# Broadcasting the gate maxima by a matrix multiplication instead of a round trip through DRAM

### What is the reference?

```python
def mlstm_chunk(carry, q, k, v, ig, lf):
    C, n, m = carry
    b = jnp.cumsum(lf, axis=-1)
    logD = b[..., :, None] - b[..., None, :] + ig[..., None, :]
    logD = jnp.where(causal, logD, -jnp.inf)
    inter = b + m[..., None]
    m_t = jnp.maximum(inter, jnp.max(logD, axis=-1))
    Dmat = jnp.exp(logD - m_t[..., None])
    w_inter = jnp.exp(inter - m_t)
    s = jnp.einsum('nhtk,nhsk->nhts', q, k) * Dmat
    ...
```

### What was edited?

The negation into `nmm`, the two transfers, their three semaphores and the DRAM tensor go. VectorE makes a negative 4x4 identity and multiplies it with the maxima, so that `nmx` holds, on each of 4 partitions, a block of 4x512 in which only that partition's head is not zero. In `k_side` PE multiplies ones, over 4 partitions, with one head's 512 columns of `nmx`; the product in `aux[:, 1]` is the negated maxima in all 128 partitions. VectorE and ScalarE read it from there.

```diff
-        nmb = at("nmb", [P, NH, SEQ], 5 * XB + 4096)
+        nmx = at("nmx", [NH, NH, SEQ], 5 * XB + 4096)
...
-        nmm = at("nmm", [NH, SEQ], G0 + 14464)
+        ni4 = sb("ni4", [NH, NH])
...
-                    a = A(wq[:, c * P:(c + 1) * P], nmb[:, h, c * P:(c + 1) * P], ACT.Exp, bias=mpb[:, c, h:h + 1])
+                    a = A(wq[:, c * P:(c + 1) * P], aux[:, 1, c * P:(c + 1) * P], ACT.Exp, bias=mpb[:, c, h:h + 1])
...
                 STT(g3[64:64 + NH, :], bcum[:, :], -1.0, mmax[:, :], ALU.mult, ALU.subtract)
-                TS(nmm[:, :], mmax[:, :], -1.0, None, ALU.mult).then_inc(s_nmm, 1)
+                TS(ni4[:, :], ident[0:NH, 0:NH], -1.0, None, ALU.mult)
                 last = mmax[:, :].rearrange("h (c t) -> h c t", c=NC)[:, :, P - 1]
                 dve.drain()
                 TT(bcum[:, 0:NC], mrun[:, 0:NC], last, ALU.subtract)
+                TT(nmx[:, :, :], mmax[:, :].unsqueeze(1).broadcast_to([NH, NH, SEQ]),
+                   ni4[:, :].unsqueeze(2).broadcast_to([NH, NH, SEQ]), ALU.mult)
                 dve.drain()
...
-                    dve.wait_ge(s_nmb, 16)
...
-                    o = STT(d_arg[:, s], nmb[:, h, s], gcol[:, c, h:h + 1], maskmin[:, :], ALU.add, ALU.min)
+                    o = STT(d_arg[:, s], aux[:, 1, s], gcol[:, c, h:h + 1], maskmin[:, :], ALU.add, ALU.min)
...
-            pool.wait_ge(s_nmm, 1)
-            pool.dma_start(maxima, nmm[:, :]).then_inc(s_nmd, 16)
-            pool.wait_ge(s_nmd, 16)
-            pool.dma_start(nmb[:, :, :], maxima.unsqueeze(0).broadcast_to([P, NH, SEQ])).then_inc(s_nmb, 16)
...
                     MM(aux[:, 0, s], ftmp[h % 2][:, s], qT[:, h, s], start=True, stop=True)
+                MM(aux[:, 1, :], ones[0:NH, :], nmx[:, h, :], start=True, stop=True)
                 transposes(At(B_K + h), At(S_K + h))
```

More of the change, by code:

```diff
@@ L234, in hybrid_layer @@
         scratch = nc.dram_tensor("scratch", (NB, ROW), F32).ap()
-        maxima = nc.dram_tensor("maxima", (NH, SEQ), F32).ap()
         s_x = [sem(f"x_loaded{k}") for k in range(KT // 2)]
@@ L272, in hybrid_layer @@
         s_grow = sem("gate_rows")
-        s_nmm = sem("maxima_negated")
-        s_nmd = sem("maxima_written")
-        s_nmb = sem("maxima_loaded")
         s_gcd = sem("gate_columns_done")
```

### Where does the old version spend its time?

One profiled execution on the slowest core, in us unless ns is written; L12 is line 12 of the kernel. 1 busy time (PEld: TensorE's weight loads), 2 busy tenths in 40 slices (PEclk: granted clock), 3 DMA queues, 4 the chain that ended last, 5 costly groups with the idle time before them and its releaser, 6 DMA issues.

```text
span 931.2 us, 19618 instructions
## 1 busy us (share of the span) xinstructions
PE 907.6 (97%) x7424; PEld 899.8 (97%) x7424; DVE 524.5 (56%) x801; ACT 365.8 (39%) x550; POOL 135.4 (15%) x182
## 2 busy tenths in 40 slices
PE   7999999999999999999999999999999999999993
PEld 6999999999999999999999999999999999999993
DVE  7874555552784444433335777777777777332334
ACT  5663333543873223322223344444444444222230
POOL 1843000002451111000006600000000000000002
PEclk9999999999999999999999999999999999999997
DMA  5414233224782221342234222222222223323222
GB/s 183 124 66 151 92 113 128 79 70 161 256 287 91 89 68 68 117 156 90 90 106 103 90 91 90 90 90 90 90 90 92 91 92 99 97 83 103 83 62 92
DMA packets 30184, 100.16 MB, mean 108 GB/s; under 512 B 4524, under 2 KB 6604, under 8 KB 29896
## 3 DMA queue, kind: packets, MB, share of 16 engines
q1 hardware_dynamic: 28528, 93.46, 30.4%
q0 software_dynamic: 1328, 5.72, 2.3%
q10 hardware_dynamic: 296, 0.55, 0.2%
HBM read 92.37 MB, written 7.35 MB: 107 GB/s over the span
## 4 chain that ended last, share of the span: by engine, by line
PE 89%; DVE 4%; POOLq 3%; issue 2%; DMA 1%; POOL 0%; DVEq 0%; ACT 0%; ACTq 0%
PE out L1293 83%; PE aux L1293 2%; PE trp L1293 2%; POOLq L1270 2%; DVE xl L784 1%; POOLq L1268 1%; PE trp L1322 1%; DVE wlo L742 1%; DVE y L1154 1%; DMA gains<-in_gains 0%; PE aux L1427 0%; DVE ftmp L1150 0%; DMA cwb<-in_conv_wb 0%; DVE mmax L820 0%; POOL out_conv_old L1254 0%
## 5 line engine op out<-in xcount | busy, mean ns | idle before, releaser
L742 DVE TENSOR_TENSOR wlo<-raw,whi 128x1024 fp32r<-128x1024 f32 (+1 forms) x149 | 189.7, 1273 | 227.3 <-ACT whi L412 227.0
L412 ACT ACTIVATE whi<-raw 128x1024 fp32r<-128x1024 f32 (+1 forms) x149 | 156.3, 1049 | 266.0 <-PE out L1293 264.3
L1293 PE MATMUL out<-xh,whi 128*128 128x260 f32 x864 | 178.7, 288 | 1.2 <-DVE wlo L742 1.2
L1293 PE MATMUL out<-xh,wlo 128*128 128x260 f32 x864 | 173.9, 283 | 0.0
L1293 PE MATMUL out<-xl,whi 128*128 128x260 f32 x864 | 173.7, 282 | 0.0
L1293 PE MATMUL out<-x2h,wlo 128*128 128x260 f32 x704 | 141.9, 283 | 0.0
L1293 PE MATMUL out<-x2h,whi 128*128 128x260 f32 x704 | 141.8, 282 | 0.0
L1293 PE MATMUL out<-x2l,whi 128*128 128x260 f32 x704 | 141.6, 283 | 0.0
L1293 PEld LDWEIGHTS out<-xh,whi 128*128 128x128 f32 x864 | 133.4, 189 | 1.9 <-DVE wlo L742 1.4
L1293 PEld LDWEIGHTS out<-xh,wlo 128*128 128x128 f32 x864 | 133.1, 188 | 0.0
L1293 PEld LDWEIGHTS out<-xl,whi 128*128 128x128 f32 x864 | 133.0, 188 | 0.0
(11 more groups left out here) (254 smaller groups left out, 1269.5 us busy)
## 6 DMA issues: line engine op xcount, KB each, us to landing
raw<-in_w_slots SPq DMA_DIRECT2D x125, 512.0 KB, 3.3
raw<-in_w_dn SPq DMA_DIRECT2D x16, 448.0 KB, 3.3
c_ring<-in_C_state SPq DMA_DIRECT2D x8, 512.0 KB, 4.9
row<-scratch SPq DMA_DIRECT2D x8, 512.0 KB, 5.6
out_C_sample<-c_ring SPq DMA_DIRECT2D x8, 512.0 KB, 3.8
raw<-in_w_dn SPq DMA_DIRECT2D x8, 512.0 KB, 3.5
xres<-in_x_all POOLq DMA_DIRECT2D x1, 2080.0 KB, 11.2
x<-in_x_all SPq DMA_DIRECT2D x3, 520.0 KB, 5.7
```

The lines of the kernel that those rows point to most:

```text
L412: return act.activation(out, in_, func, **kw_)
L742: TT(wlo[p][:, 0:width], raw[p][:, 0:width], whi[p][:, 0:width].bitcast(F32), ALU.subtract)\
L1293: return pe.matmul(*a, **k)
```

### How long did it take before?

| | |
|---|---|
| median of three runs | 932.89 us |
| the profiled execution, its span | 933.54 us, 931.2 us |
| PE, busy share | 97% |
| VectorE (DVE), ScalarE (ACT), GpSimd (POOL) | 56%, 39%, 15% |
| chain that ended last, share of PE | 89% |
| all that PE waited for other engines, in the list of waits | 8.5 us |
| `maxima<-nmm`: issue, landing after | 82.5 us, 2.0 us |
| `nmb<-maxima`: issue, landing after | 84.8 us, 6.7 us |
| first reader of `nmb` | 162.5 us |

### What was expected?

The prediction took the matrix engine (PE), busy 97% of the span, to bound the kernel. It summed 932.9 + 3.5 (four multiplications) + 0.8 (PE's loss at the handover) = 937.2 us, range 936.0 to 938.6.

### What happened to the run time?

The kernel now needs 0.61% more time.

The kernel takes 938.99 us in the median of four runs (938.55 to 939.69) against 933.14 before, measured beside it: 5.85 us more, a ratio of 1.0061 with a 95% interval of 1.0047 to 1.0076. Slower was forecast, but the time lies 0.39 us above the range. The profiled execution has a span of 936.5 us; the mean granted clock is 0.993, as before.

The account below looks back on a forecast made before the run.

Parts of the forecast that it names:

- The removed transfers were off the path: DRAM round trip starts at 82.5 us, lands within about ten; first reader runs at 162.5 us, so its end frees nobody.
- Four multiplications at 0.89 us, 3.5 us: On PE, one added FP32 multiplication per head, 512 columns, priced like the scores at 0.89 us: four heads give 3.5 us.
- The stall at the q slot, between nothing and 1.2 us, say 0.8: Added vector engine work before a handover with 1.2 us slack makes PE lose nothing to 1.2 us, say 0.8.
- the 4x4 subtraction still wait for GpSimd and `nmx` take 2.3 us: On the vector engine: 1.07 us subtraction seems to wait for GpSimd anyway; product of 4x2048 elements estimated at 2.3 us.
- of the negation's time little came back: On the vector engine, the 1.17 us negation becomes a tiny one, but little of that comes back.
- The readers change little, the accumulation bank is free in time: Reading maxima from the bank changes little on either reader; qT's update starts 165.54, takes 0.69, before next scores at 168.07.
- The way to no change, one pass of 0.2 us for each multiplication: Multiplications fit beside PE's other work, one 0.2 us pass each, and vector slack holds: 933.7 us; within 0.2% chance 0.04.

### Why the direction was right and the size too small

**Main cause.** The change puts four FP32 multiplications of 512 columns into TensorE's stream, which had no gaps there, and each costs 1.2 us: from one head's scores to the next it takes 8.29 us instead of 7.09. That is 4.8 of the 5.85 us measured (938.99 against 933.14). Nearly all of the rest, 1.1 us, is a new stall of TensorE, which waits for VectorE at the first q slot.

**The removed transfers were off the path: right.** The round trip through DRAM ended about 70 us before its first reader ran. With the new work at its cheapest (product over all 128 partitions, and `nmx`, VectorE's product of the maxima with the identity, made later) the kernel took 936.57 us, 3.58 over the kernel before, which the four multiplications explain alone (3.4); nothing was won back by leaving the transfers out.

**Four multiplications at 0.89 us, 3.5 us: the step that failed.** The prediction priced the new product by the scores' 512 columns, which run over 128 partitions. The new one runs over 4, between neighbours over 128, and costs 1.2 us: 0.86 for its columns and 0.3 for going from 128 partitions to 4 and back, which show as 0.10 us more in the scores before it, 0.19 in the product and 0.05 in the transposes behind it. With zeros in the other 124 rows, so that it ran over 128 partitions, the same product took 0.87 us, head to head 7.96, and the kernel 938.13 us, inside the predicted range; over 64 partitions it took 1.05 and 8.25 to 8.30 again. This mis-sized term, 3.5 for 4.8, put the time above the range. Of the 1.8 us that were missed it is 1.3; 0.3 come from the stall, and 0.2 from the kernel before, which itself measured 933.14 instead of 932.9.

Over 4 and over 64 partitions the weight loads of the product and of the transposes behind it started only with their own multiplications; over 128 they started 0.10 and 0.43 us ahead. The Trainium skill, TensorEngine Tiling (Array Packing), "Key Properties", says that changing the tiling mode, not just the tile, drains TensorE; the configurations listed in the same part have 128, 64 or 32 rows. The runs agree as far as they go: the narrow products paid 0.3 us each, the full one nothing. That the narrow products ran in another tiling mode is not shown by any run.

**The stall at the q slot, between nothing and 1.2 us, say 0.8: inside its bounds, with the wait on another operation.** It was 1.1 us. From the start of the negation, or of the negative identity in its place, to the end of the slot's low part VectorE took 5.9 us instead of 3.8, 2.1 more, against 1.2 us of slack. But the prediction had the 4x4 subtraction still wait for GpSimd and `nmx` take 2.3 us. The subtraction took 0.15 us instead of 1.07, and `nmx` took 3.39: it started at 69.75, GpSimd's addition ran from 69.72 to 71.00, and `nmx` ended at 73.14, 2.14 us after that. The wait for GpSimd moved from one operation to the next, and the sum of the two stayed near what was forecast (3.5 us against 3.4). And of the negation's time little came back: the negative 4x4 identity took 0.91 us instead of 1.17, and it ended at 69.60, when GpSimd's operation before ended too (69.58). Made later, on an idle VectorE, `nmx` took 2.27 us, TensorE did not wait, and the kernel took 938.32 us. The Trainium skill, SBUF — State Buffer, "SBUF: two separate sides", calls the port pair that VectorE and GpSimd share an exclusive lock, held for a whole instruction; this trace agrees, with `nmx` finishing 2.14 us after GpSimd's addition ended, about the time that it takes alone.

**The readers change little, the accumulation bank is free in time: right.** Reading the maxima from the accumulation bank instead of SBUF, the four operations that form a head's exponents on VectorE take 1.13 us together instead of 1.14, and ScalarE's four exponentials for the inter weights (`w_inter` of the reference) 1.13 instead of 1.27. The update of q that frees the bank is done 2.0 us before the next head's scores are written.

**The way to no change, one pass of 0.2 us for each multiplication: no.** Each of the four multiplications shows as two passes, and even at its cheapest a head took 0.86 us more.

### What carries over to other kernels?

Here a transfer that nobody waited for was replaced by work on the engine that sets the end, and that work was paid in full; so ask who waits for a transfer before removing it. Price a small multiplication by a row with the same number of partitions as well as of columns, or fill it up to its neighbours' 128: zeros in 124 rows made this product 0.33 us cheaper. Read a stall from start to start: the wait printed here was 0.83 us, the loss 1.1. And on an engine with 1.2 us of slack before a handover, a 2.3 us operation belongs in a later idle stretch, as long as its reader is far away.

### What did the runs show of the hardware that was not expected?

An FP32 multiplication of 512 columns over 4 or 64 partitions between others over 128 cost about 0.3 us more than one over 128 with the same columns, shared out over it and both neighbours. And the long time of a tiny operation on VectorE can be a wait for GpSimd: which of two operations is held up by GpSimd depended on when each started (the 4x4 subtraction took 1.07 us before and 0.15 after; `nmx` took 3.39 us beside GpSimd's addition and 2.27 alone).
